# Mixer and feed-forward block on 8 cores: main steps reordered, first feed-forward tile's h and first weights moved into the mixer's last steps

### What does this kernel compute?

```python
h = rmsnorm(x, norm_pre_mix); proj = h @ w_in
# aq, ak, av, mq, mk, mv, mo, mi, mf, gates = split(proj)
attn_out = sliding_window_attention(rope(aq), rope(ak), av, sinks)   # window 128, 8 q heads, 2 kv heads
mq, mk = split(silu(causal_depthwise_conv(concat(mq, mk), conv_w, conv_b)))
cell = mlstm_chunkwise(mq, mk, mv, mi + b_igate, mf + b_fgate)        # 4 heads, chunks of 128
mlstm_out = sigmoid(mo) * head_rmsnorm(cell, mlstm_head_norm)
merged = g_attn * (attn_out @ w_attn_branch) + g_mlstm * (mlstm_out @ w_mlstm_branch)
x = x + rmsnorm(merged @ w_out, norm_post_mix)
gate, up = split(rmsnorm(x, norm_pre_ffn) @ w_ffn_in)                # width 1024 -> 2 x 2816
x = x + rmsnorm((silu(gate) * up) @ w_ffn_out, norm_post_ffn)
```

### What does the change do?

**Order.** In the main steps the calls of PE, ScalarE, VectorE and GpSimd are put in another order; what each call does is the same. On PE `turn_h` and the MV projection come ahead of `scores`, `proj_kvg(2u + 1)` comes behind `proj_out(2w + 1)`, `values(2t)`, `branches(v, 0)` and `proj_mqk(u, 0)` come ahead of `cell_num(2t)`, and `branches(v, 2)` behind the transposes `turn_mo`, `turn_ao`, `turn_qk`. On ScalarE `log_f` comes ahead of `square_n`, and both `square_x` stand together; on VectorE `norm` is ahead of the second `scale_out`, `head` and `cell_floor` behind `conv(u, 0)`; on GpSimd `carry` comes first and `cell_scale` ahead of the second `add_k`. `cell_s` and `cell_num` get a wait each for what they read.

**First tile's h.** The x path runs on for two more tiles (chunks 64 to 67): it loads the first 512 rows of `out`, which have been stored long before, scales them with the feed-forward's gain (a 512 KB load into `xb[0]`, for which SyncE waits in step 29 until the last mixer head is done), transposes them in steps 31 and 32 and leaves them in the slots of `hT` where the first feed-forward tile reads them. The feed-forward block starts with its products.

**Weights.** Mixer tiles and feed-forward weights share one `arena`. GpSimd asks for the first four weight pieces behind the last merge of step 32. The next seven are asked for at the start of the feed-forward block, where no head stands ahead of them any more.

The diff, cut to its core (ScalarE's reordering is left out):

```diff
--- before.py
+++ after.py
@@ -129,16 +129,65 @@
...
+        arena = es.enter_context(nc.sbuf_tensor("arena", [128, 8 * 2 * DFF + NJB * D], BF16))
+        hTr = es.enter_context(nc.sbuf_tensor("hT", [128, 3, 8, HL + T1], BF16))
+        hT = [hTr[:, i, :, :] for i in range(3)]
...
+        EARLY = 4
+        NX = 2 * NT
+
+        def load_w(e, i):
+            if i >= NW:
+                e.wait_ge(w2_in[i % NW], 16 * (i // NW))
+            dst, src = wpieces[i]
+            e.dma_start(out=dst, in_=src).then_inc(w2_in[i % NW], 16)
+
+        def x_slot(g):
+            return g % 3 if g < NX + 2 else g - NX - 1
+
+        def x_turn(g):
+            return 16 * (g // 3 + 1 if g < NX + 2 else (g - 2) // 3 + 2)
+
...
+            Wi = carve(8, INW)
+            Wab = carve(4, D)
+            Wmb = carve(4, D)
+            Wo = carve(8, D)
+            Cz = carve(4, 130)
...
                 def cell_s(g):
+                    e.wait_ge(mqk_done, conv_all(g // 2))
                     Ps = [take(("Sm", g, par)) for par in range(2)]
...
                     e.wait_ge(cz_done, g - 2 * NP + 1)
+                    e.wait_ge(vp_done, g + 1)
...
@@ -519,38 +559,40 @@
                     c = NP < s <= NT
                     o = NP + 1 < s
                     t, u, v, w = s, s + 1, s - 1, s - 2
-                    if b:
+                    if u < NT + 2:
+                        turn_h(2 * u)
+                    if b:
+                        proj_tok("MV", 2 * t, C_MV)
                         scores(2 * t)
-                    if a:
-                        turn_h(2 * u)
-                    if b:
-                        proj_tok("MV", 2 * t, C_MV)
                     if o:
                         proj_out(2 * w)
-                    if a:
+                    if u < NT + 2:
                         turn_h(2 * u + 1)
                     if b:
+                        cell_s(2 * t)
                         turn_mk(2 * t)
-                        cell_s(2 * t)
                     if a:
                         proj_kvg(2 * u)
-                        proj_kvg(2 * u + 1)
                     if b:
                         scores_T(2 * t)
                         state_in(2 * t)
                     if o:
                         proj_out(2 * w + 1)
+                    if a:
+                        proj_kvg(2 * u + 1)
+                    if b:
+                        values(2 * t)
+                    if c:
+                        branches(v, 0)
                     if b:
                         proj_tok("MO", 2 * t, C_MO)
                     if c:
                         gates(v, 0)
+                    if a:
+                        proj_mqk(u, 0)
                     if b:
                         cell_num(2 * t)
-                        values(2 * t)
-                    if c:
-                        branches(v, 0)
-                    if a:
-                        proj_mqk(u, 0)
+                    if a:
                         proj_tok("q", 2 * u, C_AQ)
                     if c:
                         gates(v, 1)
@@ -559,37 +601,39 @@
                         proj_mqk(u, 1)
                     if c:
                         gates(v, 2)
-                        branches(v, 2)
                     if b:
                         turn_mo(2 * t)
                         turn_ao(2 * t)
                     if a:
                         turn_qk(2 * u)
+                    if c:
+                        branches(v, 2)
                     if b:
                         scores(2 * t + 1)
-                        proj_tok("MV", 2 * t + 1, C_MV)
                     if c:
                         gates(v, 3)
                         branches(v, 3)
                     if b:
+                        proj_tok("MV", 2 * t + 1, C_MV)
+                        cell_s(2 * t + 1)
                         turn_mk(2 * t + 1)
-                        cell_s(2 * t + 1)
                     if a:
                         cumsum(u)
                     if b:
                         scores_T(2 * t + 1)
                     if c:
+                        branches(v, 4)
                         gates(v, 4)
-                        branches(v, 4)
                     if b:
                         state_in(2 * t + 1)
                     if a:
                         turn_ab(u)
                     if b:
+                        cell_num(2 * t + 1)
+                    if a:
+                        proj_mqk(u, 2)
+                    if b:
                         proj_tok("MO", 2 * t + 1, C_MO)
-                        cell_num(2 * t + 1)
-                    if a:
-                        proj_mqk(u, 2)
                     if c:
                         gates(v, 5)
                         branches(v, 5)
@@ -603,9 +647,11 @@
                         gates(v, 6)
                         branches(v, 6)
                         gates(v, 7)
+                    if b:
+                        turn_mo(2 * t + 1)
+                    if c:
                         branches(v, 7)
                     if b:
-                        turn_mo(2 * t + 1)
                         turn_ao(2 * t + 1)
                     if a:
                         turn_qk(2 * u + 1)
@@ -613,11 +659,16 @@
             def sp_mix(e):
 
                 def load_x(g):
-                    if g >= 3:
+                    if g >= NX + 2:
+                        e.wait_ge(h_done, g - 1)
+                    elif g >= 3:
                         e.wait_ge(h_done, g - 2)
-                    src = xp if g < 2 * NP else xm
+                    src = xp if g < 2 * NP else xm if g < NX else out
                     r0 = (g % (2 * NP)) * 128
-                    e.dma_start(out=xb[g % 3][:], in_=src[r0:r0 + 128, :]).then_inc(x_in[g % 3], 16)
+                    if g >= NX:
+                        r0 = ((g - NX) ^ 2) * 128
+                        e.wait_ge(x_out[g % 2], 32)
+                    e.dma_start(out=xb[x_slot(g)][:], in_=src[r0:r0 + 128, :]).then_inc(x_in[x_slot(g)], 16)
 
                 def load_first(i):
                     dst, src, k0, g, w = first[i]
@@ -697,7 +748,10 @@
                     if s >= NP + 2:
                         load_xr(2 * s - 4)
                         load_xr(2 * s - 3)
-                    if s + 3 < NT:
+                    if s + 3 == NT:
+                        e.wait_ge(h_done, NX)
+                        e.dma_start(out=xb[0][:], in_=gains_d[:, 1, :]).then_inc(gf_in, 16)
+                    if s + 3 < NT + 2:
                         load_x(2 * s + 6)
                     if s + 2 < NT:
                         load_cs(s + 2)
...
@@ -997,6 +1048,10 @@
                     if 2 <= g < 2 * NP + 4:
                         b, u = at["hT", g - 2]
                         e.wait_ge(full[b], u + 1)
+                    if g >= NX:
+                        e.wait_ge(gf_in, 16)
+                        STT(out=h_sb[g % 2][:], in0=xb[x_slot(g)][:], scalar=xrs[:, g % 4:g % 4 + 1], in1=xb[0][:], op0=ALU.mult, op1=ALU.mult).then_inc(h_done, 1)
+                        return
                     TS(out=h_sb[g % 2][:], in0=xb[g % 3][:], scalar1=xrs[:, g % 4:g % 4 + 1], scalar2=None, op0=ALU.mult).then_inc(h_done, 1)
 
                 def rope(P, n, o, tj):
...
@@ -1269,25 +1324,25 @@
                     if b:
                         row_max(2 * t)
                         causal(2 * t)
+                    if o:
+                        scale_out(2 * w)
                     if a:
                         kvg(2 * u)
                         kvg(2 * u + 1)
-                    if o:
-                        scale_out(2 * w)
                     if b:
                         state(2 * t)
-                    if n:
-                        head(2 * s + 4)
+                        norm(2 * t)
                     if o:
                         scale_out(2 * w + 1)
-                    if b:
-                        norm(2 * t)
                     if c:
                         merge(v, 0)
+                    if a:
+                        conv(u, 0)
+                    if s + 2 < NT + 2:
+                        head(2 * s + 4)
                     if b:
                         cell_floor(2 * t)
                     if a:
-                        conv(u, 0)
                         rope_q(2 * u)
                         silu(u, 0)
                     if c:
@@ -1532,9 +1587,9 @@
                     n = s + 2 < NT
                     t, u, v, w = s, s + 1, s - 1, s - 2
                     if b:
+                        carry(2 * t)
                         diagonal(2 * t)
                         weigh_v(2 * t)
-                        carry(2 * t)
                     if o:
                         rstd_o(2 * w)
                     if b:
...
                         rstd_o(2 * w + 1)
+                        residual(2 * w + 1)
                     if a:
                         add_k(2 * u)
```

(58 more changed lines are left out.)

170 lines of the change are left out of this document (80 added, 90 removed).

### Where does the old version spend its time?

The page is one execution under the profiler, slowest core; times in us unless marked ns, Lnnn a source line. Parts: engine busy times, 40 slices in busy tenths (PEclk is TensorE's granted clock), DMA queues, the critical chain, the costliest instruction groups (busy, mean ns, idle before and its releaser), DMA issues. The chain is left out here.

```text
span 2286.8 us, 44753 instructions; the slowest of 8 cores (2279.3 to 2286.8 us)
## 1 busy us (share of the span) xinstructions
PE 2029.9 (89%) x13600; PEld 1181.6 (52%) x13801; DVE 994.3 (43%) x2455; ACT 839.5 (37%) x1906; POOL 950.4 (42%) x1342
## 2 busy tenths in 40 slices
PE   2887759999999999999998487999999999999998
PEld 2555426666666666666666232444444444444443
DVE  4788656666666665666663121121212121212111
ACT  3777434444544454444443121121213131212111
POOL 3888675556565556555565331202020202020202
PEclk7899879999999999999999788999999999999999
DMA  7555321111111111111111499302021211111101
GB/s 211 159 173 152 110 63 40 58 58 57 58 58 50 57 59 58 44 38 40 37 39 60 101 181 157 102 19 92 19 78 34 77 35 66 46 65 47 56 19 56
DMA packets 77544, 167.51 MB, mean 73 GB/s; under 512 B 8192, under 2 KB 36352, under 8 KB 77184
## 3 DMA queue, kind: packets, MB, share of 16 engines
q1 hardware_dynamic: 51440, 147.32, 20.2%
q0 software_dynamic: 25872, 17.30, 5.9%
HBM read 148.35 MB, written 33.55 MB: 80 GB/s over the span
## 5 line engine op out<-in xcount | busy, mean ns | idle before, releaser
L1780 PE MATMUL PS<-f_h2T,f_Wfi 128*128 128x512 bf16 x2755 | 611.3, 380 | 4.9 <-ACT f_h2T L1840 1.8
L1780 PEld LDWEIGHTS PS<-f_h2T,f_Wfi 128*128 128x128 bf16 x2816 | 274.4, 98 | 328.7 <-issue 4.9
L287 PE MATMUL PS<-hT,Wi 128*128 128x256 bf16 (+1 forms) x2816 | 352.7, 279 | 0.5 <-DVE Wi L992 0.5
L1823 PE MATMUL PS<-f_Wfo,f_actT 128*128 128x512 bf16 x1380 | 310.2, 383 | 20.9 <-DMA f_Wfo<-w_fo 19.5
L1894 DVE TENSOR_TENSOR f_actT<-f_sg,PS 128x512 bf16<-128x512 bf16 x176 | 120.9, 687 | 450.3 <-PE PS L1780 413.1
L287 PE MATMUL PS<-Wi,hT 128*128 128x512 bf16 (+2 forms) x1707 | 285.1, 307 | 30.6 <-ACT hT L753 16.2
L287 PEld LDWEIGHTS PS<-hT,Wi 128*128 128x128 bf16 x2816 | 277.6, 100 | 62.3 <-issue 8.1
L1857 ACT ACTIVATE f_sg<-PS 128x512 bf16<-128x512 f32 x176 | 104.4, 597 | 364.5 <-PE PS L1780 364.0
L1823 PEld LDWEIGHTS PS<-f_Wfo,f_actT 128*128 128x128 bf16 x1408 | 138.4, 98 | 191.4 <-issue 28.7
L287 PEld LDWEIGHTS PS<-Wi,hT 128*128 128x128 bf16 x1800 | 142.6, 100 | 142.2 <-issue 45.5
L1905 DVE SCALAR_TENSOR_TENSOR f_r<-PS,f_yst,f_gains 128x512 f32<-128x512 f32 x64 | 45.1, 746 | 309.9 <-POOL f_yst L1745 309.9
(11 more groups left out here) (169 smaller groups left out, 2969.7 us busy)
## 6 DMA issues: line engine op xcount, KB each, us to landing
xb<-xp SPq DMA_DIRECT2D x32, 512.0 KB, 3.9
xb<-xm SPq DMA_DIRECT2D x32, 512.0 KB, 4.2
xr<-xm SPq DMA_DIRECT2D x32, 512.0 KB, 4.3
out<-xr SPq DMA_DIRECT2D x32, 512.0 KB, 2.9
f_xh<-out SPq DMA_DIRECT2D x32, 512.0 KB, 5.2
f_xr<-out SPq DMA_DIRECT2D x32, 512.0 KB, 3.7
out<-f_xr SPq DMA_DIRECT2D x32, 512.0 KB, 2.6
f_Wfi<-w_fi POOLq DMA_DIRECT2D x22, 512.0 KB, 25.3
```

Source lines behind the costliest of these rows:

```text
L287: ins = e.matmul(out_ap, lhsT=l, rhs=r, start=(i == 0), stop=(i == n - 1))
L1780: ins = e.matmul(RING[u % NR], lhsT=l, rhs=r, start=(i == 0), stop=(i == n - 1))
L1823: ins = e.matmul(RING[u % NR], lhsT=actT[:, jb, c * 128:(c + 1) * 128], rhs=Wfo[:, jb, nh * 512:(nh + 1) * 512], start=(jb == 0), stop=(jb ...
```

### How long did it take before?

| | us |
|---|---|
| median of three runs | 2285.7 (2283.07 to 2563.01) |
| the profiled execution | 2288.3 |
| its span on the slowest core (core 4) | 2286.8 |
| spans of the eight cores | 2279.3 to 2286.8 |
| PE busy / share of the span | 2029.9 / 89% |
| VectorE, GpSimd, ScalarE busy | 994.3, 950.4, 839.5 |

### Faster or slower?

New time over old: 0.9709, so faster.

| | before | after |
|---|---|---|
| median of the runs | 2285.7 us (3 runs, 2283.1 to 2286.1) | 2218.2 us (4 runs, 2217.8 to 2220.6) |
| ratio, 95% interval | | 0.9709 [0.9695, 0.9722] |
| profiled execution, its span | 2288.3, 2286.8 (core 4) | 2217.9, 2216.4 (core 0) |
| last mixer `residual` ends | 1291.2 | 1240.3 |
| from there to PE's last weight wait | 142.6 | 121.2 |

Executions in which the cores of a die show a lower granted clock for a long time, as a fourth one of the kernel before at 2563.0 us, are some per cent longer and are left out of the times and ratios of this document.

What follows compares the result with a forecast made beforehand. PE was taken to bound the main steps and the weight stream the transition. Gains of 37.2, 1.1, 1.5, 4.0 and 20.4 less costs of 4.0 and 1.0 made 59.2 us; 2288.3 - 59.2 - 2.6 gave 2227 us, range 2203 to 2258.

Steps and rivals of the forecast that it cites:

- The stall that bounds the steps: Full main steps: PE's wait at `cell_num` for `scale_out`, 24.1 us over twelve steps, goes; new waits are 1.3 us a step.
- Rival C: Main steps: the wait only moves, to `turn_mo`, `turn_qk` or a bank, 2.5 to 3.8 us a step; 2255 us, chance 0.24.
- B: Main steps: no wait of PE is left in them; 2210 us, chance 0.14.
- the floor: Full main steps: a step without PE waits takes 57.0 us, from 60.8 less 3.8 of waits.
- Steps 16 and 17: First two of these main steps: gains of 4.0 us (0 to 5) in step 16 and 1.5 in step 17.
- Steps 31 and 32: End of the mixer: four added `turn_h` and a longer wait at `turn_mo` in step 31 cost 4.0 us.
- The transition: Mixer to feed-forward: the weight stream ends last; its last piece lands at 1413.4 instead of 1433.8, a gain of 20.4 us.
- parts 3 and 4: Early weight pieces, a cost of 1.0 us (0 to 4), and the transition, a gain of 20.4 us.
- Rival D: Transition: the weight stream is not the bound, so all 31 us of earlier start come out; 2216 us, chance 0.05.
- The seven later tiles keep their pace: Feed-forward tiles after the first: no change in their time.
- A: The forecast itself: 2214 to 2240 us with steps of 57.3 to 59.3 us, chance 0.50.
- Rival F: Main steps: slower than before, as a late first `scale_out` delays PE through `kvg(2u + 1)` once a step; chance 0.03.

Runs made afterwards that it cites:

- num_back2: The changed kernel with `cell_num` again ahead of `values`, `branches(v, 0)` and `proj_mqk(u, 0)`, and VectorE's second `scale_out` ahead of `norm`: 2230 us, ratio 0.9748.
- path_only: The changed kernel with its main steps in the old order, keeping the early h and the four early weight pieces: 2276 us, ratio 0.9958.
- late_xr: The changed kernel with the first feed-forward tile's residual rows requested only after the last weight piece has landed: 2213.2 us, ratio 0.9672.

### Why was the prediction right, and which term was mis-sized?

- **The stall that bounds the steps** was the right one, and it went as forecast. In its place stand 0.81 us at `turn_mo` (forecast 0.7) and 0.33 at `scores(2t + 1)` (0.2); the 0.4 forecast at `turn_qk` did not appear. 1.2 us a step against 1.3. Rival C (the wait only moves, 2.5 us or more) is out, and so is B (none is left).
- **The term that was mis-sized is the floor**, "57.0 us for a step in which PE never waits". It measured 56.2 (57.39 - 1.22), and with 0.1 us less of waits it makes the 11.0 us of gain that the sum did not have (48.2 against 37.2). For the old order the floor was right: core 1, whose records are complete, shows 57.01 us of busy PE in s = 28 at a clock of 1.00, and the 56.25 of the earlier trace rows lacks records. What was wrong is to carry it over to the new order as if reordering could change only the waits: at the same clock PE was busy for 0.8 us less a step. `num_back2`, which undoes one of the moves, brings 0.4 of that back at a clock of 1.00 (56.6 us); where the other 0.4 comes from stays open. The clock falls are not the error. The sum starts from 61.4 and goes to a floor read in a step at 1.00, so it has them: 0.6 us a step, 61.4 to 60.8.
- **Steps 16 and 17** gave 5.0 us (1.0 lost before step 16, 7.0 won in it, 1.0 lost in step 17) against 5.5, by luck: 3.0 too little in the one and 2.5 too much in the other. The wait for `mo_out` in step 16 fell from 27.2 to 20.6. Step 17 won nothing where 1.5 was expected. **Step 30** gave 1.1, as forecast.
- **Steps 31 and 32** cost 3.4 us against 4.0; `turn_mo` of step 31 waits 2.7 us where it waited 0.8, 1.9 more against 2.2. `path_only` shows the same cost from the other side, 3.7.
- **The early pieces** cost nothing on the slowest core (3.16 us from last residual to block against 3.14) where 1.0 was expected; on cores 4 and 5 the store of the last rows took 3.9 and 4.1 us to land instead of 2.8 and 2.7, and the block began 1.2 and 1.4 us later.
- **The transition** gave 21.4 us against 19.4 for parts 3 and 4 together; the last weight wait ends 117.3 us behind the block's first request, 118.3 forecast. Rival D (the stream is no bound) is out by PE's 28 us of waits for weights, and `late_xr` shows it from the side: 1 MB taken off the stream is time won. The ratio of 0.90 between summed engine time and elapsed time carried over from one kernel to the other.
- **"The seven later tiles keep their pace"** missed by 1.9 us on the slowest core, of which 1.1 is one wait of PE in the second tile, for the h of the third (L1830, at 1419.7). On the middle core it is 0.2 (853.2 to 853.4).
- **What the levels hide.** The gain by spans is 70.4 us, 11.2 over the sum, but the profile of before stood 2.6 above its median and that of after at it, so 8.4 us of error are left. The range held the time, in its lower third, and the steps of 57.4 us lie on the edge of A's (57.3 to 59.3).
- **Rival F** (the loop through the `kvg` products) had no row in PE's waits.
